# Eight more weight blocks of a hybrid layer in the seven-product form, and the queries' rotation spread over all partitions

**Trace summary.** One profiled execution on the slowest core, in us unless ns is written; L12 is line 12 of the kernel. 1 busy time (PEld: TensorE's weight loads), 2 busy tenths in 40 slices (PEclk: granted clock), 3 DMA queues, 4 the chain that ended last, 5 costly groups with the idle time before them and its releaser, 6 DMA issues. The chain is left out here.

```text
span 1975.0 us, 36678 instructions
## 1 busy us (share of the span) xinstructions
PE 1963.0 (99%) x14570; PEld 1847.8 (94%) x14570; DVE 1148.6 (58%) x2950; ACT 405.4 (21%) x983; POOL 1087.8 (55%) x723
## 2 busy tenths in 40 slices
PE   9999999999999999999999999999999999999999
PEld 7788889999899999999999899999999999999998
DVE  4244535888856567524888866567713387454441
ACT  2241521111321222110111322122102025220000
POOL 1000038675065587757676144577776674348783
PEclk9999999999999999999999999999999999999999
DMA  5314445444344455445454344454444442445544
GB/s 211 134 43 135 150 152 176 149 155 146 129 150 150 150 171 171 161 159 172 145 169 151 128 150 142 145 180 165 165 166 157 143 150 92 144 150 171 171 161 139
DMA packets 43112, 298.67 MB, mean 151 GB/s; under 512 B 4992, under 2 KB 6144, under 8 KB 8960
## 3 DMA queue, kind: packets, MB, share of 16 engines
q1 hardware_dynamic: 42560, 295.42, 43.7%
q10 hardware_dynamic: 384, 0.92, 0.2%
HBM read 294.35 MB, written 1.05 MB: 150 GB/s over the span
## 5 line engine op out<-in xcount | busy, mean ns | idle before, releaser
L713 PE MATMUL bank<-arena,ring 128*128 128x128 f32 (+2 forms) x3814 | 607.0, 313 | 0.9 <-ACT arena L1301 0.6
L713 PEld LDWEIGHTS bank<-arena,ring 128*128 128x128 f32 x3814 | 543.0, 191 | 45.5 <-ACT arena L1301 3.1
L713 PE MATMUL bank<-xn,ring 128*128 128x128 f32 (+3 forms) x3232 | 509.2, 313 | 0.0
L713 PEld LDWEIGHTS bank<-xn,ring 128*128 128x128 f32 (+1 forms) x3232 | 459.0, 191 | 36.7 <-issue 3.7
L713 PE MATMUL bank<-arena 128*128 128x128 f32 (+5 forms) x2856 | 368.9, 285 | 0.0
L713 PEld LDWEIGHTS bank<-arena 128*128 128x128 f32 (+1 forms) x2856 | 342.9, 192 | 10.2 <-issue 2.2
L713 PE MATMUL bank<-arena,h_res 128*128 128x128 f32 x2600 | 310.7, 276 | 1.9 <-POOL h_res L1749 1.2
L713 PEld LDWEIGHTS bank<-arena,h_res 128*128 128x128 f32 x2600 | 299.4, 192 | 4.7 <-POOL h_res L1749 2.4
L1745 POOL TENSOR_TENSOR arena<-ring 128x1024 f32<-128x1024 f32 (+1 forms) x96 | 225.1, 2345 | 133.3 <-DMA ring<-wstream 132.7
L1745 POOL TENSOR_TENSOR h_res<-ring 128x1024 f32<-128x1024 f32 (+1 forms) x91 | 212.2, 2332 | 112.6 <-DMA ring<-wstream 95.7
L1804 DVE SCALAR_TENSOR_TENSOR bank<-arena,par,bank 128x256 f32<-128x256 f32 x640 | 259.4, 483 | 15.6 <-issue 8.2
(11 more groups left out here) (245 smaller groups left out, 1809.6 us busy)
## 6 DMA issues: line engine op xcount, KB each, us to landing
ring<-wstream SPq DMA_DIRECT2D x264, 1024.0 KB, 4.8
ring<-wstream SPq DMA_DIRECT2D x16, 768.0 KB, 4.3
cst<-consts SPq DMA_DIRECT2D x1, 2488.0 KB, 14.8
h_res<-tokens SPq DMA_DIRECT2D x2, 544.0 KB, 5.3
out<-arena SPq DMA_DIRECT2D x4, 256.0 KB, 5.4
ring<-wstream SPq DMA_DIRECT2D x2, 288.0 KB, 2.8
par<-params SPq DMA_DIRECT2D x1, 541.5 KB, 9.3
arena<-arena ACTq DMA_DIRECT2D x4, 128.0 KB, 5.8
```

What stands on the lines that cost most here:

```text
L713: return pe.matmul(o, lhs, rhs, start=start, stop=stop, skip_group_check=True)
```

**Starting point.**

| what | value |
| --- | --- |
| time, median of 3 runs | 1977.15 us (1975.28 to 1977.37) |
| the profiled execution | 1976.86 us, its span 1975.0 us |
| busy: PE, DVE, ACT, POOL | 1963.0, 1148.6, 405.4, 1087.8 us |
| granted TensorE clock, mean | 0.999 |
| eight `cx` blocks and four `cb` blocks, layer L0 | from 458.59 to 549.70 us |
| the same, layer L1 | from 1066.29 to 1157.40 us |
| VectorE busy from 509 to 537 us (four slices of 7 us) | 6.90, 6.96, 7.00, 6.80 us |
| POOL busy from 509 to 544 us | 0 us |
| VectorE addition 128x512 with both inputs in SBUF, POOL idle (L2230, at 534.04 us) | 0.69 us |

**Reference program.**

```python
def hybrid_layer(x, rope_attn, rope_idx, norm1_g, w_in, ...):
    h = rms_norm(x, norm1_g)
    proj = h @ w_in
    q, k, v, iq, ik, iw, a_in, c_in, g_in = jnp.split(proj, IN_SPLITS, axis=-1)

    q = partial_rope(rms_norm(q.reshape(B, S, 8, 128), q_norm_g), *rope_attn)   # rotates 32 of 128
    k = partial_rope(rms_norm(k.reshape(B, S, 2, 128), k_norm_g), *rope_attn)
    ...
    y_attn = dsa_attention(q, k, v, iq, ik, iw) @ w_attn_out    # keeps the 64 best keys of a query

    a = causal_dwconv(a_val * jax.nn.sigmoid(a_gate), conf_conv_w) + conf_conv_b   # 31 taps
    y_conf = jax.nn.silu(layer_norm(a, conf_ln_g, conf_ln_b)) @ w_conf_out

    c_b, c_c, c_x = jnp.split(c_in, 3, axis=-1)                 # 1024 columns each
    y_sc = (c_b * causal_dwconv(c_c * c_x, sc_conv_w)) @ w_sc_out
    ...
```

**Change tried.** The eight blocks `cx0` and `cx1` of each layer go from the plain form to the seven-product form. Their parts come in the same places of TensorE's list; VectorE gets eight calls of `unite` (`cx0_in`) in its list, GpSimd eight calls of `mix`, and ScalarE copies one product of a block in place of moving all four results. GpSimd's three operations for the rotation of the queries (32 partitions x 2048) are dropped. In their place ScalarE's queue copies the 32 rotated rows of each pair of heads to other partitions (`rotary_rows`), VectorE rotates 128 partitions x 512 in three operations, and four more transfers bring the rows back. The final scaling of the tokens' residual (`x_res`, L0 only) is spread over GpSimd's g blocks, and the sums of the layer norm move behind the `cx1` mixes.

```diff
@@ -108,8 +108,8 @@
...
         fast(n + "g", "w_in_2", l, 12, 1, lambda it, q: go + 256 * it)
-        pl(n + "cx0", "w_in_2", l, 2, 2, 8, two(co + 1024, co + 2048))
-        pl(n + "cx1", "w_in_2", l, 2, 2, 8, two(co + 1536, co + 2560))
+        fast(n + "cx0", "w_in_2", l, 2, 2, lambda it, q: co + 1024 + 1024 * q + 256 * it)
+        fast(n + "cx1", "w_in_2", l, 2, 2, lambda it, q: co + 1536 + 1024 * q + 256 * it)
         pl(n + "cb", "w_in_2", l, 2, 2, 8, seq(co))
@@ -157,7 +157,7 @@
...
 
-FAST = [f"L{l}.{part}" for l in range(2) for part in ("a", "q", "k", "v", "iq", "g", "conf", "sc", "attn", "o", "up", "down")] 
+FAST = [f"L{l}.{part}" for l in range(2) for part in ("a", "q", "k", "v", "iq", "g", "cx0", "cx1", "conf", "sc", "attn", "o", "up", "down")] 
 FAST += [f"C.{part}" for part in ("mqk", "mv", "rqk", "rv", "rg", "gate", "ret", "o", "up", "down")]
@@ -267,7 +267,7 @@
...
     add("dup", np.concatenate([np.kron(np.ones((1, 2)), np.eye(64))] * 2, 0))
-    for name, args in (("mla", (TA, ROPE, ROPE, 10000.0, 2)), ("attn", (S, 128, 32, 500000.0, 1)),
+    for name, args in (("mla", (TA, ROPE, ROPE, 10000.0, 2)), ("attn", (S, 32, 32, 500000.0, 4)),
                        ("idx", (S, 64, 16, 500000.0, 2)), ("ret", (S, 128, 128, 10000.0, 1))):
@@ -480,7 +480,7 @@
...
         sems["landed0"], sems["landed1"] = sem("landed0"), sem("landed1")
-        iq_halves, q_halves, k_halves = sem("iq_halves"), sem("q_halves"), sem("k_halves")
+        iq_halves, q_rows, q_back, k_halves = sem("iq_halves"), sem("q_rows"), sem("q_back"), sem("k_halves")
         tables_in, params_in, gains_in, consts_in, stored = (
@@ -582,7 +582,7 @@
...
                 return "h_res"
-            return "c" if block[0] == "C" else {"a": "ya", "q": "ya", "k": "ya", "v": "ya", "iq": "ya", "g": "ya", "conf": "iq", "sc": "iq", "attn": "iq", "o": "iq", "up": "mg", "down": "mg"}[block[1]]
+            return "c" if block[0] == "C" else {"a": "ya", "q": "ya", "k": "ya", "v": "ya", "iq": "ya", "g": "ya", "cx0": "ya", "cx1": "ya", "conf": "iq", "sc": "iq", "attn": "iq", "o": "iq", "up": "mg", "down": "mg"}[block[1]]
 
@@ -611,9 +611,10 @@
...
             def logits(h):
-                for event in ([("C.mqk0", h // 2), (L + "mqkn", h // 4)] if pair else
-                              [(L + "rotated", "q"), (L + "rotated", "k")]):
+                for event in ([("C.mqk0", h // 2), (L + "mqkn", h // 4)] if pair else [(L + "rotated", "k")]):
                     pe.wait_ge(*e.at(event))
+                if not pair:
+                    pe.wait_ge(q_back, 64 * (int(L[1]) + 1))
                 b = e.take(side, (L + "s", h))
@@ -1126,27 +1127,32 @@
...
 
-                halves(L + "cx0", 0, 8, [P, P], x256, S)
+                def cx0(F, n, c=0):
+
+                    key = (F, f"cx{c}", n // 2, n % 2)
+                    fast_block(key, key, of_tokens(xn), (F, "x"))
+
+                cx0(F, 0)
                 spread()
-                halves(L + "cx0", 1, 8, [P, P], x256, S)
-                halves(L + "cx0", 2, 8, [P, P], x256, S)
+                cx0(F, 1)
+                cx0(F, 2)
                 pe.wait_ge(*e.at((L + "ikr",)))
...
                 index_products(0, 3)
-                halves(L + "cx0", 3, 8, [P, P], x256, S)
+                cx0(F, 3)
                 index_products(3, 6)
-                halves(L + "cx1", 0, 8, [P, P], x256, S)
+                cx0(F, 0, 1)
                 index_products(6, 8)
+                cx0(F, 1, 1)
                 centre_sums(L + "ln", 1, lambda j: sel[:, 0, :], [(L + "ln", "total")])
-                halves(L + "cx1", 1, 8, [P, P], x256, S)
-                halves(L + "cx1", 2, 8, [P, P], x256, S)
+                cx0(F, 2, 1)
+                cx0(F, 3, 1)
                 b = e.take("beside", (L + "ln", "var"))
...
                 ins.then_inc(*e.side_done((L + "ln", "var")))
-                halves(L + "cx1", 3, 8, [P, P], x256, S)
                 for q in range(4):
@@ -1461,28 +1467,35 @@
...
 
+                def rotary_rows(it):
+
+                    pair = qk0[:, 2 * it:2 * it + 2, :]
+                    act.wait_ge(*e.at((L + "qg", it)))
+                    act.dma_start(qk[32 * it:32 * it + 32, 0:2, :], pair[0:32]).then_inc(q_rows, 16)
+                    act.dma_start(qk[32 * it:32 * it + 16, 2:4, :], pair[16:32]).then_inc(q_rows, 16)
+                    act.dma_start(qk[32 * it + 16:32 * it + 32, 2:4, :], pair[0:16]).then_inc(q_rows, 16)
+
                 for it in range(4):
...
                         gained(it - 1)
+                        rotary_rows(it - 1)
                 first_product((F, "k", 0, 0))
...
                 gained(3)
+                rotary_rows(3)
                 first_product((F, "v", 0, 0))
...
                     first_product((F, "iq", it, 0))
+                out_of((L + "ik", 0, 0), ik0[0:72, 0, :], rows=72, event=(L + "ik0",))
                 for part in ("c11", "c12", "c22"):
...
                         act.dma_start(iq[a:a + 8, :, :], iq0[b:b + 8, :, :]).then_inc(iq_halves, 16)
-                out_of((L + "ik", 0, 0), ik0[0:72, 0, :], rows=72, event=(L + "ik0",))
-                act.wait_ge(*e.at((L + "qg", 3)))
-                for a, b in ((0, 16), (16, 0)):
-                    act.dma_start(qk[a:a + 16, 0:8, :], qk0[b:b + 16, 0:8, :]).then_inc(q_halves, 16)
                 act.wait_ge(*e.at(("pe", (L + "qk", "sum"))))
@@ -1505,12 +1518,6 @@
...
                                bias=small[:, 62:63]).then_inc(*e.frees((L + "qk", "qsum"), (L + "qk", "q_rms")))
-
-                def product_in(c, n):
-
-                    dst = (ys, scp[:, :, 2:S + 2])[n % 2]
-                    for t in range(2):
-                        out_of((f"{L}cx{c}", n, t), dst[:, 4 * c + 2 * (n // 2) + t, :], event=(f"{L}cx{c}", "in", n, t))
 
@@ -1525,22 +1532,25 @@
...
 
-                product_in(0, 0)
-                product_in(0, 1)
+                first_product((F, "cx0", 0, 0))
+                first_product((F, "cx0", 0, 1))
                 act.wait_ge(*e.at((L + "qkn", 0)))
...
                     act.dma_start(qk[a:a + 16, 8:10, :], qk0[b:b + 16, 8:10, :]).then_inc(k_halves, 16)
-                product_in(0, 2)
+                first_product((F, "cx0", 1, 0))
                 index_terms(0, 3)
-                product_in(0, 3)
+                first_product((F, "cx0", 1, 1))
                 index_terms(3, 6)
-                product_in(1, 0)
+                first_product((F, "cx1", 0, 0))
                 index_terms(6, 8)
+                first_product((F, "cx1", 0, 1))
                 centred_squares(L + "ln", 8, lambda j: ac[:, j, :])
-                product_in(1, 1)
-                product_in(1, 2)
+                first_product((F, "cx1", 1, 0))
+                first_product((F, "cx1", 1, 1))
                 root((L + "ln", "var"), sq[:, 0, 0:S], D, RMS_EPS, (L + "ln", "rms"))
-                product_in(1, 3)
+                act.wait_ge(*e.at((L + "rotated", "q")))
+                for it in range(4):
+                    act.dma_start(qk0[0:32, 2 * it:2 * it + 2, :], qk[32 * it:32 * it + 32, 0:2, :]).then_inc(q_back, 16)
                 for j in range(8):
@@ -1762,9 +1772,10 @@
...
                         mix(b)
-                    if L == "L0" and b == ("L0", "g", 11, 0):
+                    tile = (1, 2, 4, 5, 7, 8, 9, 10)
+                    if L == "L0" and b[:2] == ("L0", "g") and b[2] in tile:
                         pool.wait_ge(*e.at(("N3", "inv")))
-                        for j in range(ND):
+                        for j in (tile.index(b[2]),):
                             pool.tensor_tensor(out=x_res[:, j, :], in0=x_res[:, j, :], in1=tmp[:, 2, 0:S],
@@ -1774,22 +1785,14 @@
...
                             pool.wait_ge(*e.at(event))
-                    if b == (L, "g", 11, 0):
-                        q, swap = qk0[0:32, 0:8, :], qk[0:32, 0:8, :]
-                        cos, sin = (C(f"attn.{f}", slice(0, 32))[:, 0:S].unsqueeze(1).broadcast_to(q.shape)
-                                    for f in ("cos", "sin"))
-                        pool.wait_ge(q_halves, 32 * (int(L[1]) + 1))
-                        pool.tensor_tensor(out=swap, in0=swap, in1=sin, op=ALU.mult).then_inc(*e.step((L + ".rot", "sin")))
-                        pool.tensor_tensor(out=q, in0=q, in1=cos, op=ALU.mult).then_inc(*e.step((L + ".rot", "cos")))
-                        pool.wait_ge(*e.at((L + ".rot", "sin")))
-                        pool.wait_ge(*e.at((L + ".rot", "cos")))
-                        pool.tensor_tensor(out=q, in0=q, in1=swap, op=ALU.add).then_inc(*e.step((L + ".rotated", "q")))
+                    if b == (L, "cx1", 0, 1):
                         for j in (6, 7):
...
                             pool.wait_ge(*e.at(event))
+                    if b == (L, "cx1", 1, 1):
                         gather(L + ".ln", S, sq)
@@ -2343,34 +2346,46 @@
...
 
+                def cx0_in(n, c=0):
+
```

(24 more changed lines are left out.)

**Predicted.** TensorE bounds the kernel (99% busy), but VectorE's fuller list would delay it: 2.6 us plus 5 us of contention in each of two layers, 15 us less a little overlap, giving 1991 us, range 1980 to 2004 us; slower 0.83.

**Outcome.** Slower: a run takes 1.3% more time than it did.

The changed kernel takes 2001.88 us (median of 4 runs, 2000.93 to 2003.7) against 1976.22 us for the kernel before in the same job (median of 4, 1975.16 to 1977.37). The ratio is 1.0131, with a 95% interval of 1.0118 to 1.0143: slower, by 25.7 us. The span of the profiled execution is 1999.4 us against 1975.0 us.

The account below looks back on a forecast made before the run.

Parts of the forecast that it names:

- VectorE's list is what TensorE waits for, at the third cb block: First cb product ends its first bank at 538.6 us; TensorE, there at 530.5 us, waits some 8 us; stretch 2.6 us later.
- The list as a whole is too long, not one place in it: From g blocks to first cb product, VectorE's 14.4 us of results and 2.1 us of rotation use up both idle times.
- Contention of 5 us a layer: GpSimd's mixes slow VectorE's index rotation, sixteen scores, centring and both rotations: 2 to 10 us a layer, likeliest 5.
- The sum: 2 x (2.6 + 5) = 15 us, 1991 us: Two layers, each 2.6 us later plus 5 us contention: 15 us, less a little overlap, giving 1991 us.
- 11 us of gain: TensorE's saving if nobody else came in between: eight blocks in each of two layers, 16 x 0.69 us, down to 1966 us.
- Beside the results only the rotation has a price; the transfers and the moved scaling have none: On VectorE, the queries' rotation adds three operations of 0.69 us, 2.1 us; transfers have room; no term for the scaling.
- GpSimd and the transfers have room: In the seven-product blocks, GpSimd's mix takes 4.9 us in a block of 6.25 us, and the transfers have room.
- The other side: VectorE's list runs ahead, some 1970 us: VectorE's list runs ahead, perhaps through overlapping drains, and TensorE keeps part of its gain: some 1970 us; faster had 0.09.

**Why the prediction was right, and where it was mis-sized.**

The main cause: VectorE had no room for the results of eight more blocks and for what GpSimd's mixes of them took from it, and TensorE waited for the PSUM banks that VectorE empties. The seven-product form saved TensorE 0.66 us on each of 16 blocks, 10.5 us. In return it stood still for 27.5 us in the two layers (for L0 2.48, 0.63, 2.97 and 7.64 us), and the blocks right behind those waits took 8.8 us more, 8.5 us of it at a lower granted clock. With GpSimd's mixes of these blocks cut to one column the time fell from 2001.88 to 1985.77 us, with VectorE's additions cut to 1995.94 us, and with both cut to 1980.34 us; with the blocks left plain and the rest of the change kept it was 1974.96 us.

- *VectorE's list is what TensorE waits for, at the third cb block.* Right in kind, and in the total of the waits. The idle times of 2.94 and 5.90 us were used up, and a result took 1.80 us (forecast 1.8 us). The forecast of 8 us of wait was without contention; with its 5 us it is 13 us a layer, all at this block. Measured were 13.7 and 13.8 us a layer, but only 7.64 and 8.94 us at this block. Not foreseen were the shorter waits ahead of it, 6.1 us in L0 and 4.8 us in L1, for banks that the cx results themselves held and, 0.63 us, for the sum of squares. The forecast had the first cb product end at 538.6 + 5 = 543.6 us; it started at 543.83 us and ended at about 544.2 us. The two agree better than they should, and that is luck: VectorE's list grew by 3.3 us more than forecast and began 2.6 us earlier than assumed.
- *The list as a whole is too long, not one place in it.* Implied, and shown for the changed kernel: with the first two cb products moved ahead, the wait moved from the third cb block to the first conf block (9.92 us), and the time was 2004.55 us.
- *Contention of 5 us a layer.* Right in kind, too small. The list grew by 16.0 us; with 14.2 us for the eight results and 3.1 us for the queries' rotation (forecast 2.1 us), less 8.8 us of idle time, 7.5 us are left for contention in L0. The extra 1.0 us of that rotation is contention too: two of its three operations took 1.21 us each beside GpSimd's sums for the layer norm, and 0.68 us each where those sums were over, with the additions alone cut. The scores bear most of it: the last four took 7.54 us against 2.05 us, the first six 4.3 against 2.3 us. The index rotation took 1.1 us more and the scaling of the queries 0.4 us more, the keys' rotation 1.1 us less (3.05 us before, beside the same sums, 1.99 us now). With the mixes cut the scores were back at 2.05 us and the kernel 16.1 us faster. The Trainium skill, page "SBUF — State Buffer", section "SBUF: two separate sides", says that VectorE and GpSimd share one port pair under an exclusive lock, which a VectorE operation with two SBUF inputs also needs against a GpSimd operation that reads SBUF, and that the loser waits for the whole instruction. The trace agrees: scores of up to 2.46 us beside mixes of 2.35 and 2.53 us, and convolution steps with an input in PSUM unchanged at 0.40 us.
- *The sum: 2 x (2.6 + 5) = 15 us, 1991 us.* This is the step that missed, by 11 us, inside the range. In its own terms the forecast is 11 us of gain against 26 us of waits (2 x 13.1); measured were 10.5 us of gain and 27.5 us of waits, so these two nearly hold. What it put at nothing is the clock behind the waits: it priced the two cb blocks behind the wait at 13.9 us, and they took 16.35 and 16.85 us; in L1 the granted clock was 0.66 on average over 8.4 us behind a wait of 8.9 us. Over both layers the slower blocks come to 8.8 us (cb pairs of 15.74, 16.35, 14.28 and 16.85 us against 13.98 us, and 1.5 us in one cx block); the 0.3 us of the third pair fell at full clock, behind a wait of 2.34 us. The Trainium skill, page "TensorE: Matmul & The Clock Gate", section "Part 1: The HAM clock gate (the "warmup" mystery)", has the array at 1.2 GHz when idle and at 2.4 GHz when busy; the trace agrees in that the lower granted clocks shown here stood behind waits (of 2.97, 7.64 and 8.94 us, for instance), but not behind every wait was the clock lower.
- *Beside the results only the rotation has a price; the transfers and the moved scaling have none.* Right: with the rotation, the transfers and the scaling alone the kernel took 1974.96 us, ratio 0.9991 (0.9981 to 1.0), no loss and no gain that is shown. An early wait of 0.91 us went away, which the forecast had not counted.
- *GpSimd and the transfers have room.* Right for TensorE: in the changed kernel no wait for a mix or for a load came up in the stretches. But what the mixes did to VectorE was worth 16.1 us, and GpSimd also makes the last sum ahead of the mean, and with four of the eight blocks in the form and that sum's product in its old place, TensorE waited 3.0 us a layer there.
- *The other side: VectorE's list runs ahead, some 1970 us.* It did not. VectorE idled for TensorE ahead of the layer norm only once the mixes were cut (1.84 us; 3.04 us with the additions cut too), and then the part behind it set the end: with both cut, 32.2 us from the mean to the first cb product, against TensorE's 27.8 us. That the mean's sum had moved one block later in TensorE's order was in the diff, and the forecast did not price it; in the changed kernel itself VectorE reaches the mean 9.8 us after the sum began (509.76 against 499.99 us), so there it did not count.

Open: why of two equal waits of 2.48 us the one in L0 was followed by a full clock (the next 16 products took 2.02 us) and the one in L1 was not (3.52 us), and what the mean's later place costs by itself. The account of the changed kernel leaves 1.1 us unassigned.

**What to carry to other kernels.**

When one engine bounds a kernel and a rewrite shortens its work by giving more to another, add up the other engine's list between two fixed points, idle time and contention with it, and compare it with the shortened work: here 86 us of VectorE stood between the last g result and the bank that TensorE wanted. Price a wait of TensorE higher than its length, for slower products behind it come on top (8.8 us for 27.5 us here). Where a helper engine works beside the loaded one, count what they take from each other as part of the price of the rewrite (16.1 of 26.9 us here). And moving the instruction that frees a buffer helps only if the list as a whole ends early enough; otherwise the wait reappears at the next buffer.

**What the runs showed of the hardware that was not expected.**

- A short wait can cost nearly as much again. With four of the eight blocks in the form, TensorE stood still for 3.03 us in L1; in the 7.2 us behind it the granted clock was 0.57 on average, and two plain blocks took 16.52 us in place of 13.98 us. The stretches of that kernel (stretch: us, busy us and instructions of PE, PEld, DVE, ACT, POOL, then granted clock, DMA share, GB/s):

```profile
1087.00:1103.00 16.00, 16.00 (x102) 14.15 (x102) 15.05 (x41) 2.92 (x8) 0.00 (x0) 1.00 0.21 69
1103.75:1106.78 3.03, 0.00 (x1) 0.00 (x1) 3.00 (x7) 0.60 (x1) 1.51 (x2) 0.89 0.74 300
1106.78:1114.00 7.22, 7.22 (x19) 5.85 (x20) 7.05 (x13) 3.03 (x9) 3.74 (x5) 0.57 0.00 0
1114.00:1122.00 8.00, 8.00 (x39) 7.04 (x38) 7.79 (x19) 1.14 (x3) 0.67 (x1) 1.00 0.37 131
```

- Contention between VectorE and GpSimd depends on when, not only on how much. With fewer additions on VectorE, its eight centring operations moved in beside the mixes and took 8.14 us in place of 4.42 us, five of the first scores 5.79 us in place of 2.86 us, and 4.6 of the 7 us that the cut had freed in L0 were lost again ahead of the first cb product.
